# A down projection as seven block products of a 2x2 split, product by product over all chunks

## The edit

The hidden matrix, the weight and the output are cut 2x2: tokens into halves of 544, the hidden chunks into even and odd ones (11 pairs), the output features into halves of 512. Seven products of quarter size replace the eight quarter products, and the sums and differences they need are formed as follows. Those of the hidden chunks are formed by VectorE during the up stage and stored beside the chunks. Those of the weight are formed by VectorE in place: the weight's four quarters are loaded into SBUF as they come free and stay there. Each product runs over all 11 pairs before the next begins, in segments of three pairs, four column blocks a segment. An item (one pair of one product) takes one 128 x 544 piece of hidden data from DRAM and a 128 x 512 piece of weight; ScalarE rounds both, VectorE and GpSimd form the low halves, in a ring of six entries. VectorE adds each finished product to the parts of `xT` that it belongs to, and the final norm runs behind the last product. Some buffers are merged into one allocation.

```diff
-DGROUPS = ((0, 6), (6, 12), (12, 18), (18, FC))
+PAIRS = FC // 2
...
+        RING, ENTRY = 6, 2 * HT + 8 * P
+        ring = []
+        for r, start in enumerate((h0, h0 + 17248)):
+            for e in range(RING):
+                ring.append(rounded(start + e * ENTRY, [f"{n}{r}_{e}" for n in ("d_bhi", "d_blo", "d_whi", "d_wlo")],
+                                    [HT, HT, 4 * P, 4 * P]))
...
+        def sum_pair(dve, l, j, n):
+
+            v = nc.vector
+            even = gate_of(2 * j)
+            e_lo, e_hi, o_lo, o_hi = even[:, 0:HT], even[:, HT:], gate_odd[:, 0:HT], gate_odd[:, HT:]
+            if n == 0:
+                dve.wait_ge(sem("up_a"), FC * l + 2 * j + 2)
+                dve.wait_ge(*kept_z(l, j))
+                i = v.tensor_tensor(t3_buf, o_hi, e_hi, ALU.subtract)
+            elif n == 1:
+                dve.wait_ge(*pair_summed(l, j, 1))
+                i = v.tensor_tensor(e_hi, e_hi, e_lo, ALU.subtract)
+            elif n == 2:
+                dve.wait_ge(*pair_summed(l, j, 2))
+                i = v.tensor_tensor(t2_buf, o_hi, e_hi, ALU.subtract)
+            else:
+                dve.wait_ge(*pair_summed(l, j, 3))
+                dve.wait_ge(*kept_even(l, j % 2, j // 2, 32))
+                i = v.tensor_tensor(e_lo, t2_buf, o_lo, ALU.subtract)
+            i.then_inc(sem("up_t"), 1)
...
+        D_ORDER = ("P1", "P2", "P7", "P6", "P5", "P3", "P4")
+        D_MOVES = {"P1": "B11", "P2": "B21", "P7": "T3", "P6": "T2", "P5": "T1", "P3": "B22", "P4": "T4"}
+        D_STAYS = {"P1": "11", "P2": "12", "P7": "21", "P6": "21", "P5": "11", "P3": "12", "P4": "22"}
+        D_SUMS = {"P7": ("21", "11", "21", ALU.subtract), "P6": ("21", "22", "21", ALU.subtract),
+                  "P5": ("11", "21", "11", ALU.add), "P3": ("12", "12", "21", ALU.subtract)}
+        D_LANDS = ("11", "12", "21", "22")
+        D_LOADS = ((0, 3), (3, 7), (7, PAIRS))
+        QUADS = KC // 2
+        ITEMS = len(D_ORDER) * PAIRS
+        LAST0 = ITEMS - PAIRS
+        SUM_LEAD = RING + 1
+        D_BANKS = (6, 0, 2, 4)
+        D_SEGS, D_SEGS_LAST = ((0, 3), (3, 6), (6, 9), (9, PAIRS)), ((0, 3), (3, 6), (6, PAIRS))
...
-        def down_pe(pe, E, l):
-            pe.wait_ge(*read_at(l, FC - 1, "C21"))
-            for f, e in DGROUPS:
...
-                for c, n in down_cols(l, f, e):
-                    hi, lo = split_panel(pe, E, n)
-                    cols_of = [slice(u * P, (u + 1) * P) for u in range(n // P)]
-                    if c == 0:
-                        lead_down(pe, E, e - f, lambda s, k: [w[:, k, cols_of[s]] for w in (hi, lo)], act_of, made,
-                                  None if f else read_at(l, FC - 1, "C12"))
-                    for u in range(0 if c else 2, n // P):
-                        split_unit(pe, E, u % 2, e - f, lambda k: (hi[:, k, cols_of[u]], lo[:, k, cols_of[u]]), act_of)
-                    panel_used(E, 1)
...
+            def moving(n):
+                if n >= 4:
+                    sp.wait_ge(*low_done("b", l, n - 4))
+                sp.dma_start(stage(n), keep_view(l)[:, n // PAIRS, n % PAIRS]).then_inc(sem(f"d_in{n % 4}"), 16)
...
+        def high_b(act, l, n):
+
+            if n < RING:
+                act.wait_ge(*made_at(l, FC - 1, ("P1", "P1", "P2", "P2", "P6", "P6")[n]))
+            elif n < LAST0 or n >= LAST0 + RING:
+                act.wait_ge(*item_used(l, n - RING))
+            elif n == LAST0:
+                act.wait_ge(*low_done("w", l, LAST0 - 1))
+            act.wait_ge(*moves_in(l, n))
+            nc.scalar.copy(entry(n)[0], stage(n)).then_inc(sem("d_bhi"), 1)
+
+        def high_w(act, l, n):
+
+            name, j = item(n)
+            if name in D_SUMS:
+                act.wait_ge(*sum_done(l, n))
+            else:
+                act.wait_ge(*landed(l, D_STAYS[name], j))
+            nc.scalar.copy(entry(n)[2], stay(D_STAYS[name], j)).then_inc(sem("d_whi"), 1)
+
+        def low_b(dve, l, n):
+            dve.wait_ge(*high_done("b", l, n))
+            nc.vector.tensor_tensor(entry(n)[1], stage(n), entry(n)[0].bitcast(F32), ALU.subtract).then_inc(sem("d_blo"), 1)
+
+        def low_w(pool, l, n):
+            name, j = item(n)
+            pool.wait_ge(*high_done("w", l, n))
+            nc.gpsimd.tensor_tensor(entry(n)[3], stay(D_STAYS[name], j), entry(n)[2].bitcast(F32), ALU.subtract)\
+                .then_inc(sem("d_wlo"), 1)
+
+        def sum_w(e, engine, l, n):
+
+            name, j = item(n)
+            dst, a, b, op = D_SUMS[name]
+            if name in ("P7", "P6"):
+                e.wait_ge(*landed(l, "21" if name == "P7" else "22", j))
+            engine.tensor_tensor(stay(dst, j), stay(a, j), stay(b, j), op).then_inc(sem("d_sum"), 1)
...
+        def down_pe(pe, E, l, tail=None):
+
+            for i in range(len(D_ORDER)):
+                last = i == len(D_ORDER) - 1
+                for k0, k1 in D_SEGS_LAST if last else D_SEGS:
+                    for q in range(QUADS):
+                        if k0 == 0 and i:
+                            pe.wait_ge(*evicted(l, i - 1, q))
+                        if k0 == 0 and i == 1:
+                            pe.wait_ge(*copied(l, q))
+                        if k0 == 0 and i == 0:
+                            pe.wait_ge(*read_at(l, FC - 1, ("U3", "C12a", "C21", "C12")[q]))
+                        for j in range(k0, k1):
+                            n = PAIRS * i + j
+                            if q == 0:
+                                pe.wait_ge(*low_done("b", l, n))
+                                pe.wait_ge(*low_done("w", l, n))
+                            xh, xl, wh, wl = entry(n)
+                            c = slice(q * P, (q + 1) * P)
+                            for m, (w, x) in enumerate(((wh, xh), (wh, xl), (wl, xh))):
+                                for t in range(2):
+                                    mm = nc.tensor.matmul(ps[:, D_BANKS[q] + t, 0:QT], w[:, c], x[:, t * QT:(t + 1) * QT],
+                                                          start=j == 0 and m == 0, stop=j == PAIRS - 1 and m == 2)
+                            if q == QUADS - 1:
+                                mm.then_inc(sem("d_item"), 1)
+                        if k1 == PAIRS and q < QUADS - 1:
+                            mm.then_inc(sem("d_quad"), 1)
+                        if k1 == PAIRS and last and tail:
+                            tail(q)
...
+            for n in range(3, ITEMS):
+                high_b(act, l, n)
+                high_w(act, l, n)
+                i, j = n // PAIRS, n % PAIRS
+                if i == 1 and j in (3, 4):
+                    if j == 3:
+                        act.wait_ge(sem("up_a"), FC * (l + 1))
+                        act.wait_ge(*kept_z(l, PAIRS))
+                    for q in (range(QUADS - 1), (QUADS - 1,))[j - 3]:
+                        act.wait_ge(*quad_done(l, 0, q))
+                        nc.scalar.copy(two(v_buf[q]), product_banks(q)).then_inc(sem("d_copied"), 1)
+                if i in (2, 5) and 6 <= j < 10:
+                    square((0 if i == 2 else QUADS) + j - 6)
+                if n == LAST0 + RING - 1:
+                    for e in range(2 * QUADS, 3 * QUADS):
+                        square(e)
+                    act.wait_ge(*item_used(l, LAST0 - 1))
+                    for u in range(QUADS):
+                        scaled(u, slice(0, T))
+                if n >= LAST0 + RING and n < LAST0 + RING + QUADS:
+                    scaled(QUADS + n - LAST0 - RING, slice(HT, T))
...
+            def evict(i, q):
+                name = D_ORDER[i]
+                got = product_banks(q)
+                dve.wait_ge(*quad_done(l, i, q))
+                lo, hi = q, QUADS + q
+                if name == "P1" and q == 0:
+                    dve.wait_ge(*x_again(l, 0))
+                if name == "P7" and q == 0:
+                    dve.wait_ge(*x_again(l, 1))
+                if name == "P1":
+                    dve.wait_ge(*copied(l, q))
+                if name == "P6":
+                    v.tensor_tensor(two(v_buf[q]), two(v_buf[q]), got, ALU.add).then_inc(sem("d_evict"), 1)
+                    return
+                targets = {"P1": ((lo, 0),), "P2": ((lo, 0),), "P7": ((hi, 0), (hi, 1)), "P5": ((lo, 1), (hi, 1)),
+                           "P3": ((lo, 1),), "P4": ((hi, 0),)}[name]
+                for u, half in targets:
+                    x = two(x_half(u, half))
+                    ins = v.tensor_tensor(x, x, got, ALU.subtract if name == "P4" else ALU.add)
+                ins.then_inc(sem("d_evict"), 1)
...
+            for n in range(3, ITEMS):
+                low_b(dve, l, n)
+                if 2 * PAIRS <= n + SUM_LEAD < LAST0:
+                    dve.wait_ge(*low_done("w", l, n + SUM_LEAD - PAIRS))
+                    sum_w(dve, v, l, n + SUM_LEAD)
+                i, j = n // PAIRS, n % PAIRS
+                if i == 0 and 3 <= j < 7:
```

(285 more changed lines are left out.)

415 lines of the change are left out of this document (155 added, 260 removed), and 4 rows, old and new, of the table SERVED.

## The program it belongs to

```python
D_MODEL = 1024; FFN_HIDDEN = 2816      # float32 throughout, 1088 tokens in all

def rmsnorm(x, g):
    xf = x.astype(F32)
    y = xf * lax.rsqrt(jnp.mean(xf * xf, axis=-1, keepdims=True) + RMS_EPS)
    return (y * g.astype(F32)).astype(x.dtype)

def ffn(x, norm_g, w_gu, w_down):
    h = rmsnorm(x, norm_g)
    g, u = jnp.split(h @ w_gu, 2, axis=-1)
    return x + (jax.nn.silu(g) * u) @ w_down

for layer in range(DEPTH):             # 2: an even and an odd layer
    xp = even_layer(xp, ...) if layer % 2 == 0 else odd_layer(xp, ...)
    xp = ffn(xp, norm_ffn[layer], w_gate_up[layer], w_down[layer])
    ...                                # the same for xs
y_prompt = rmsnorm(xp, norm_final)
y_sample = rmsnorm(xs, norm_final)
```

## Where the time went without the edit

| what | us |
|---|---|
| time, median of 3 runs | 2755.77 (2753.39 to 2757.33) |
| the profiled execution's own time | 2752.53 |
| its span in the profile | 2750.9 |
| TensorE (PE) busy | 2686.1 (98%) |
| VectorE (DVE) busy | 1316.2 (48%) |
| ScalarE (ACT) busy | 1004.2 (37%) |
| GpSimd (POOL) busy | 1100.0 (40%) |

### Profiler output for the unedited kernel

One profiled execution on the slowest core, in us unless ns is written; L12 is line 12 of the kernel. 1 busy time (PEld: TensorE's weight loads), 2 busy tenths in 40 slices (PEclk: granted clock), 3 DMA queues, 4 the chain that ended last, 5 costly groups with the idle time before them and its releaser, 6 DMA issues.

```text
span 2750.9 us, 48942 instructions
## 1 busy us (share of the span) xinstructions
PE 2686.1 (98%) x19876; PEld 2430.8 (88%) x19876; DVE 1316.2 (48%) x2246; ACT 1004.2 (37%) x2110; POOL 1100.0 (40%) x890
## 2 busy tenths in 40 slices
PE   8999999999999999999999999999999999999999
PEld 6866676666679999999999999978999999999998
DVE  3122257776563755555632251285375555562224
ACT  4022213766542644444310021175164444430004
POOL 2431000212232577767622232235267667762230
PEclk9999999999999999999999999999999999999999
DMA  7764310310543222222342211200322222243221
GB/s 236 198 173 141 90 31 26 89 32 2 159 127 117 68 75 71 82 84 71 128 157 95 83 46 40 53 8 19 95 71 71 86 79 71 76 163 117 94 98 66
DMA packets 233522, 246.87 MB, mean 90 GB/s; under 512 B 40010, under 2 KB 209023, under 8 KB 231938
## 3 DMA queue, kind: packets, MB, share of 16 engines
q1 hardware_dynamic: 222784, 211.06, 24.1%
q0 software_dynamic: 7616, 30.14, 3.6%
q10 hardware_dynamic: 2898, 2.54, 0.3%
HBM read 195.87 MB, written 52.93 MB: 90 GB/s over the span
## 4 chain that ended last, share of the span: by engine, by line
PE 67%; DVE 4%; POOL 1%; DMA 1%; ACT 1%; issue 1%; SPq 0%; DVEq 0%; POOLq 0%; ACTq 0%
PE ps L2593 32%; PE ps L2344 21%; PE ps L2382 3%; PE ps L2360 2%; PE ps L3463 2%; PE ps L3183 1%; PE ps L3043 1%; PE ps L3164 1%; DVE part L2732 1%; PE ps L3147 1%; PE ps L2003 1%; PE ps L1991 1%; PE ps L2038 0%; DMA arena<-in_w_down 0%; DVE arena L2457 0%
## 5 line engine op out<-in xcount | busy, mean ns | idle before, releaser
L2593 PE MATMUL ps<-part,block_hi 128*128 128x272 f32 x4768 | 792.9, 288 | 8.6 <-DVE blocks L2794 4.9
L2593 PEld LDWEIGHTS ps<-part,block_hi 128*128 128x128 f32 x4768 | 676.7, 189 | 9.4 <-DVE blocks L2794 5.3
L2593 PE MATMUL ps<-part,block_lo 128*128 128x272 f32 x2672 | 531.6, 289 | 0.0
L2855 POOL TENSOR_TENSOR block_lo<-arena,block_hi 128x512 fp32r<-128x512 f32 x296 | 406.4, 1405 | 51.3 <-ACT block_hi L2648 44.7
L2344 PE MATMUL ps<-spot,w_hi 128*128 128x352 f32 (+1 forms) x2124 | 410.1, 327 | 1.7 <-POOL w_lo L2321 1.1
L2593 PEld LDWEIGHTS ps<-part,block_lo 128*128 128x128 f32 x2672 | 409.7, 189 | 1.0 <-issue 1.0
L2344 PEld LDWEIGHTS ps<-spot,w_hi 128*128 128x128 f32 x2124 | 354.2, 188 | 2.4 <-POOL w_lo L2321 1.4
L2320 POOL CAST w_hi<-arena 128x1536 fp32r<-128x1536 f32 (+2 forms) x41 | 70.3, 1715 | 551.2 <-DMA arena<-in_w_down 351.2
L2344 PE MATMUL ps<-spot,w_lo 128*128 128x352 f32 x1116 | 243.5, 326 | 0.0
L626 PE MATMUL ps<-arena 128*128 128x352 f32 (+1 forms) x768 | 242.5, 473 | 0.0
L2473 DVE TENSOR_TENSOR arena<-arena,ps 128x352 f32<-128x352 f32 x168 | 79.3, 527 | 330.5 <-PE ps L2344 239.6
(11 more groups left out here) (498 smaller groups left out, 4125.8 us busy)
## 6 DMA issues: line engine op xcount, KB each, us to landing
arena<-in_w_gate_up SPq DMA_DIRECT2D x176, 256.0 KB, 3.8
a_keep<-arena SPq DMA_DIRECT2D x44, 544.0 KB, 2.7
arena<-a_keep SPq DMA_DIRECT2D x44, 544.0 KB, 5.5
arena<-in_w_down SPq DMA_DIRECT2D x24, 768.0 KB, 4.6
arena<-in_cache_nsa_slc_kv SPq DMA_DIRECT2D x112, 128.0 KB, 2.6
arena<-in_cache_nsa_cmp_kv SPq DMA_DIRECT2D x109, 128.0 KB, 2.3
arena<-in_w_in_even SPq DMA_DIRECT2D x9, 1024.0 KB, 6.5
x_keep<-arena SPq DMA_DIRECT2D x16, 544.0 KB, 4.9
```

The costliest lines, as they stand in the source:

```text
L2593: mm = nc.tensor.matmul(ps[:, b + j, 0:QT], y, z[:, j * QT:(j + 1) * QT], start=first and m == 0, stop=last and m == 2)
L2855: p.tensor_tensor(block_of(q, "lo", a), block_f[q % 2]["lo", a], block_of(q, "hi", a).bitcast(F32), ALU.subtract).then_inc(sem("up_lo"), 1)
```

## Expected

TensorE was taken to set the pace where the change acts. From 2755.8 us, less 58.4 for products, 6 and 5 for joints, plus 4 for slower starts, came about 2690 us, range 2678 to 2714 us.

## Timing with the edit

New time over old: 0.9855, so faster.

The kernel takes 2713.65 us (median of 4 runs, 2711.54 to 2724.5) where the kernel before, timed beside it, takes 2756.09 us: a ratio of 0.9855 with a 95% interval of 0.9827 to 0.9883. It is faster by 42 us; the forecast was 66 us. The profiled execution took 2711.63 us, with a span of 2710.0 us.

What follows compares the result with a forecast made beforehand.

Steps and rivals of the forecast that it cites:

- The products: Down projections: 1584 products at 260.9 us become 1848 narrower ones at 231.7 us in a layer, 58.4 us less in both.
- The preparation: Down projection, each pair: GpSimd 1.405 us and VectorE under 2 us fit within TensorE's 3.01 us.
- slow starts: Start of each down projection: about 4 us left as a loss.
- Behind layer 0: Joint after layer 0's projection, TensorE busy 12.00 of 17.00 us: earlier residual columns and squares gain 6 us.
- Behind layer 1: Final transposes move behind or beside the last products; the 10 us end grows about 3 us, net 5 us less.
- The rival mechanism: Projections: load, rounding, low half and ring can't keep up; at 3.6 us a pair, about 2782 us; slower: 0.05.

## Looking back

### Why the forecast gain was right in kind and too large

**The products: right.** The forecast replaced 1584 wide products of 0.1647 us in a layer by 1848 narrow ones of 0.1254 us, 58.4 us less in both layers. In a kernel in which GpSimd stands still during the down projection (ScalarE writes a plain copy where GpSimd formed the low half of a weight block, so that low part is left out), the narrow ones run at 0.1256 us without a wait, and the kernel takes 2688.5 us, which is 67 us under the kernel before.

**The preparation: wrong, and the main cause of the missing time.** An item is one pair of chunks in one product. The forecast said that VectorE's part of an item, one subtraction, often a weight sum, and evictions of 0.72 us each, stays under 2 us and so under the 3.01 us that TensorE needs. The only VectorE instruction that it had a price for was an eviction, which reads one input from PSUM. Subtractions and sums read both from SBUF, and while GpSimd forms a low half they take up to 1.8 us where they take 0.7 us otherwise: in the kernel after 1.05 us for a subtraction and 1.23 us for a sum, in the mean. All of VectorE's work in layer 0's projection came to 190.9 us for 77 items, 2.48 us an item; with GpSimd standing still it came to 131.8 us, 1.71 us an item, which the forecast's 2 us would have held.

Even 2.48 us is less than 3.01 us, so it is not the average that makes TensorE wait but the moments. GpSimd forms the low half of a weight block for each item, and as three pairs are released together, both engines work at the same time. Where the third to the sixth product begin, four subtractions and four sums stand ahead of the evictions of the product before in VectorE's order, and TensorE waits up to 3 us there for its PSUM banks. In all it waits 14.1 us in the first layer's projection and 9.5 us in the second's; the forecast had left 4 us, for slow starts. Only 2.4 of these 23.6 us are waits for GpSimd itself. With GpSimd standing still, and VectorE's instructions and their order unchanged, the kernel took 2688.5 us, not 2713.7 us: 25 us, where 24 us were missing to the forecast of 2690 us.

The two figures agree so closely partly by luck. In the profiled executions the two projections became 16.3 and 14.4 us shorter with GpSimd standing still, 31 us in all. That is more than the 23.6 us of waits: the products on either side of a wait start further apart than the wait alone (2.2 us more over layer 0), and in layer 1, behind the 3 us wait that ended at 2622, the granted clock was 0.56 for 7 us, which cost 2.8 us. Of the 31 us, 4.5 were lost because that execution reached the first up stage later, for a reason that is not shown, and 3 at the joint behind layer 0, where GpSimd splits the next layer's weights and one addition of VectorE took 4.71 us beside it. The forecast, in turn, did not count the 2.3 and 3.4 us that TensorE waited in the projections of the kernel before, which went too.

**How the slow instructions reach TensorE.** Through VectorE's order: with the weight sums put behind the evictions, and GpSimd's work as it was, the kernel took 2697.9 us, 16 of the 25 us. With the weight sums left out it took 2695.7 us. Most of the waits that remain are for low halves at the start of layer 0's projection and before its last product's end, which neither of these edits touches. There VectorE also has work that the forecast did not count in an item, sums of the last hidden pair at the start (1.8 us each) and splits for the next layer at the end (up to 2.4 us each).

**Where it could have been read.** The kernel before already held the price, in rows that the forecast passed over. List of VectorE's groups, then the spread of one line (ns, shortest/median/longest), kernel before:

```profile
L2844 DVE TENSOR_TENSOR blocks<-blocks,rstd 128x1088 f32<-128x1088 f32 x42 | 97.7, 2326 | 0.0
...
L2843 DVE TENSOR_TENSOR arena<-arena,rstd 128x544 f32<-128x544 f32 x42 | 65.5, 1559 | 1.4
...
L2736 DVE TENSOR_TENSOR arena<-arena 128x1088 f32<-128x1088 f32 x16 | 20.3, 1287 | 0.5
...
L2844 DVE TENSOR_TENSOR blocks<-blocks,rstd x42: 1279/2378/2386, 956.5 to 2472.0; 128x1088 f32<-128x1088 f32 x42
```

L2844 and L2736 have the same shape and two SBUF inputs, yet take 2.33 and 1.29 us, and L2844 itself takes 1.28 us at the shortest; L2843 takes 1.56 us, over twice the 0.72 us of an eviction of its shape. L2844 runs in the up stage beside a busy GpSimd (308 of 434 us in layer 0). The Trainium skill, page "SBUF — State Buffer", section "SBUF: two separate sides", calls the port pair that VectorE shares with GpSimd "an exclusive lock, not a bandwidth split" for a VectorE instruction with two SBUF inputs against a GpSimd one that reads SBUF. The trace agrees: a weight sum that began beside a GpSimd instruction in the kernel after took 1.78 us and ended 0.55 us behind it, while an eviction beside GpSimd kept its 0.70 us.

**The joints: one right, one wrong.** Behind layer 0 the forecast gained 6 us; about 17 us between the last product and the second group of the next projection became 11 us. Behind layer 1 the forecast gained 5 us, as transposes would leave the places between products and the end grow by only 3 us, and nothing came: from the up stage's end to the end of the span, less products and waits, it took 18.9 us before (283.2 - 260.9 - 3.4) and 18.8 us with GpSimd standing still (250.5 - 231.7). Of 72 transposes, 48 stood ahead of the last product's end before and 8 do now; the end behind that product grew from 10.2 to 16.6 us.

**The rival mechanism** in the forecast, that the chain of load, rounding, low half and ring can't keep up, was the right place with a far smaller size: not 0.6 us an item all along, but single waits of up to 3.4 us, mostly at the joints of products. Loads were not what held it up: no wait of TensorE in the two projections is for a DMA, and the chain that ended last has no DMA in them, though ScalarE waited for loads for 7.6 us in layer 0.

### What to carry to other kernels

Price a VectorE instruction from a row with the same kind of inputs, and look for the same shape at two lengths: where GpSimd works beside it, an instruction with two SBUF inputs can take over twice its own time (1.78 us for 0.68 us here), while one with a PSUM input kept its 0.71 us. Put what frees another engine's buffers (here evictions) ahead of work that is only needed items later. Where an engine is busy for 77% of a stage (VectorE here, 190.88 of 248.40 us) and still makes TensorE wait, ask in which order and at which moments its work comes. Here another order alone, with the evictions first, brought the kernel from 2713.7 to 2697.9 us.

### What the runs showed of the hardware that was not expected

A VectorE addition of two 128x512 SBUF tensors took 0.68 us with GpSimd at rest and up to 1.80 us beside it; GpSimd's own subtraction took 1.28 to 1.31 us undisturbed and 1.63 us in the mean. The evictions' mean was 0.71 to 0.72 us in every run, also with GpSimd's work doubled. Doubling GpSimd's 154 instructions of 1.6 us cost 105 us. TensorE's waits in the two projections grew by 78 us of that, from 23.6 to 101.6 us; the other 27 us are products that ran slower, while the granted clock was 0.91 in the mean of each of these stages (1.00 and 0.99 without the doubling). Stretches of that run around a wait of 12 us that ended at 1598 (length, PE busy, PEld, DVE, ACT, POOL busy, granted clock, DMA share, GB/s):

```profile
1590.00:1598.00 8.00, 0.00 (x0) 0.00 (x0) 8.00 (x8) 2.29 (x4) 6.62 (x4) 0.57 0.39 104
1598.00:1600.00 2.00, 1.84 (x8) 1.84 (x9) 2.00 (x5) 0.00 (x0) 0.00 (x0) 0.50 0.00 0
...
1602.00:1604.00 2.00, 2.00 (x18) 2.00 (x18) 1.17 (x2) 0.00 (x0) 0.00 (x0) 1.00 0.53 139
```

While TensorE stood still the granted clock fell to the lower level, 1.2 GHz (0.50), and the first 2 us of work behind the wait hold 8 products; once it is back at 2.4 GHz (1.00), 2 us hold 18.
